# One fp32 decoder chain on one core: first chunk in three weight slots, small loads reordered, modulation slots and slot splits placed anew

**Profiler page.** The page is one execution under the profiler, slowest core; times in us unless marked ns, Lnnn a source line. Parts: engine busy times, 40 slices in busy tenths (PEclk is TensorE's granted clock), DMA queues, the critical chain, the costliest instruction groups (busy, mean ns, idle before and its releaser), DMA issues.

```text
span 1627.6 us, 19797 instructions
## 1 busy us (share of the span) xinstructions
PE 1488.7 (91%) x7242; PEld 1217.9 (75%) x7243; DVE 1234.3 (76%) x1687; ACT 914.7 (56%) x1180; POOL 4.2 (0%) x16
## 2 busy tenths in 40 slices
PE   6899989998999987988899998958799999999995
PEld 5788877786788876866788887736688788878884
DVE  4767898667668886767777875794588988888887
ACT  6546653447555644455433334555377776787774
POOL 0000000000000000000000000000000000000000
PEclk9999999999999999999899998988699999999998
DMA  8454457773344464652567683212288788889882
GB/s 331 181 211 161 172 219 273 304 263 130 130 179 183 157 256 182 251 188 78 208 257 265 236 313 124 104 52 78 80 313 314 303 337 294 316 304 333 308 317 97
DMA packets 54264, 358.16 MB, mean 220 GB/s; under 512 B 7088, under 2 KB 8112, under 8 KB 13360
## 3 DMA queue, kind: packets, MB, share of 16 engines
q1 hardware_dynamic: 51392, 353.47, 58.4%
q0 software_dynamic: 144, 2.10, 0.3%
q10 hardware_dynamic: 2656, 1.64, 0.3%
HBM read 356.13 MB, written 1.05 MB: 219 GB/s over the span
## 4 chain that ended last, share of the span: by engine, by line
PE 68%; DVE 17%; ACT 6%; issue 5%; DMA 2%; ACTq 0%; PEldq 0%; DVEq 0%; PEld 0%; SPq 0%
PE ps L422 20%; PE ps L424 20%; PE ps L423 19%; DVE wlo L1361 6%; PE ps L808 2%; ACT whi L951 2%; DMA rw<-router_dram 2%; DVE tok L1513 1%; PE ps L533 1%; DVE tok L1934 1%; PE ps L579 1%; PE ps L514 1%; DVE acc L1384 1%; DVE attn_scratch L1601 1%; ACT attn_scratch L1100 1%
## 5 line engine op out<-in xcount | busy, mean ns | idle before, releaser
L1361 DVE TENSOR_TENSOR wlo<-raw,whi 128x2048 fp32r<-128x2048 f32 (+1 forms) x303 | 651.1, 2171 | 179.3 <-ACT whi L951 166.8
L951 ACT ACTIVATE whi<-raw 128x2048 fp32r<-128x2048 f32 (+1 forms) x303 | 546.7, 1822 | 267.9 <-PE ps L424 265.7
L422 PE MATMUL ps<-whi,xhi 128*128 128x512 f32 (+3 forms) x1360 | 536.9, 395 | 25.4 <-DVE wlo L1361 16.4
L424 PE MATMUL ps<-whi,xlo 128*128 128x512 f32 (+3 forms) x1360 | 525.1, 386 | 0.0
L423 PE MATMUL ps<-wlo,xhi 128*128 128x512 f32 (+3 forms) x1360 | 524.7, 386 | 0.0
L422 PEld LDWEIGHTS ps<-whi,xhi 128*128 128x128 f32 x1360 | 259.3, 191 | 85.9 <-issue 19.2
L424 PEld LDWEIGHTS ps<-whi,xlo 128*128 128x128 f32 x1360 | 258.7, 190 | 52.5
L423 PEld LDWEIGHTS ps<-wlo,xhi 128*128 128x128 f32 x1360 | 259.6, 191 | 47.6
L422 PE MATMUL ps<-whi,ahi 128*128 128x512 f32 x440 | 178.7, 406 | 12.8 <-DVE wlo L1361 12.8
L423 PE MATMUL ps<-wlo,ahi 128*128 128x512 f32 x440 | 175.3, 398 | 0.0
L424 PE MATMUL ps<-whi,alo 128*128 128x512 f32 x440 | 175.3, 398 | 0.0
(11 more groups left out here) (247 smaller groups left out, 1168.4 us busy)
## 6 DMA issues: line engine op xcount, KB each, us to landing
raw<-stream_dram SPq DMA_DIRECT2D x318, 1024.0 KB, 5.2
raw<-stream_dram SPq DMA_DIRECT2D x30, 512.0 KB, 4.2
attn_scratch<-toep_dram POOLq DMA_DIRECT2D x1, 2048.0 KB, 9.5
raw<-stream_dram SPq DMA_DIRECT2D x2, 528.0 KB, 3.9
h<-x_dram SPq DMA_DIRECT2D x1, 1024.0 KB, 5.4
y<-tok SPq DMA_DIRECT2D x2, 512.0 KB, 2.7
head_scratch<-w_s_dram ACTq DMA_DIRECT2D x1, 512.0 KB, 18.4
gates<-fg_dram ACTq DMA_DIRECT2D x1, 512.0 KB, 21.6
```

The costliest lines, as they stand in the source:

```text
L422: pe.matmul(o, xh, wh, start=start, stop=False)
L424: return pe.matmul(o, xl, wh, start=False, stop=stop)
L951: act.activation(whi[:, q % SPL, 0:w], raw[:, s % RAW, 0:w], ACT.Copy).then_inc(sem("hi_done"), 1)
L1361: dve.tensor_tensor(wlo[:, q % SPL, 0:w], raw[:, s % RAW, 0:w], whi[:, q % SPL, 0:w].bitcast(F32), ALU.subtract).then_inc(sem("lo_done"), 1)
```

**Timings so far.**

- Median of 3 runs: 1628.25 us (1626.71 to 1629.65)
- The profiled execution's own time: 1629.31 us
- Its span in the profile: 1627.6 us
- TensorE busy with matmuls: 1488.7 us (91%)
- VectorE busy: 1234.3 us (76%)
- ScalarE busy: 914.7 us (56%)
- Read from memory: 356.13 MB, 219 GB/s over the span

**Reference program.**

```python
def first_block(x, ...):
    for l in range(DEPTH):                       # 2 layers: gMLP, then chunked attention
        if l < N_A_LAYERS:
            h = h + gmlp_mixer(rmsnorm(h, a_norm_g[l]), a_w_in[l], a_v_norm_g[l], a_w_s[l], a_b_s[l], a_w_out[l])
        else:
            ...                                  # kv projection, q projection, attention, output projection
        h = h + conv_ffn(rmsnorm(h, f_norm_g[l]), f_w_in[l], f_conv_w[l], f_conv_b[l], f_w_down[l])
    return rmsnorm(h, final_norm_g)

def ada_modulation(c, w, b):                     # one for each layer of the second stack
    mod = jax.nn.silu(c) @ w + b
    return jnp.split(mod[:, None, :], 6, axis=-1)
```

**Modification.** The first chunk's 8 blocks come in slots of 2, 2 and 4 blocks instead of 4 and 4, and `x` is loaded in two halves, each with its own semaphore. The four rounds that turn and split `x` alternate with the splits of these slots. On ScalarE's queue the positions and the table of rows go first and are waited for by themselves; `vg` has its own semaphore, waited for where it is used; the router's weights (`rw`) go to GpSimd's queue, and TensorE waits for them at the router. ScalarE loads the table of its Identity function ahead of the first data. VectorE's rotary angles come ahead of its next splits. In the stream, two modulation slots move from the end of the first feed-forward part's input product (`up0`) to behind the slots 4 and 5 of the first projection, and those in the two `down` products move from behind slots 1, 3, 5, 7, 9 and 11 to behind 3, 4, 6, 7, 9 and 10. In `convolve`, the split of one more slot goes between the taps and the silu in the last turn but one, and another slot is split ahead of the last turn.

```diff
@@ -93,6 +93,7 @@
 
 
 ADA = 24
+FIRST = [2, 2, 4]
 
 
 class Plan:
@@ -104,13 +105,13 @@
         self.nq = 0
         left = [ADA, ADA]
 
-        def add(widths, layer=None, first=0):
+        def add(widths, layer=None, behind=()):
             for i, w in enumerate(widths):
                 self.kind.append("w")
                 self.width.append(w)
                 self.q.append(self.nq)
                 self.nq += 1
-                if layer is not None and i >= first and i % 2 and left[layer]:
+                if i in behind:
                     n = ADA - left[layer]
                     left[layer] -= 1
                     self.kind.append("a")
@@ -121,27 +122,32 @@
         def begin(name):
             self.at[name], self.qat[name] = len(self.kind), self.nq
 
-        def proj(name, n, order=None, kt=KT, layer=None, first=0):
+        def proj(name, n, order=None, kt=KT, layer=None, behind=(), first=None):
+
             begin(name)
-            add([k * w for _, w in chunks_of(n, order) for k in slots_of(kt, w)], layer, first)
+            parts = [slots_of(kt, w) for _, w in chunks_of(n, order)]
+            if first:
+                parts[0] = first
+            add([k * w for (_, w), ks in zip(chunks_of(n, order), parts) for k in ks], layer, behind)
 
         def expert():
             add([SLOT] * 10 + [SLOT // 2] * 2 + [SLOT] * 5 + [SLOT // 2])
 
-        proj("gmlp_in", 2 * D, G_ORDER)
-        proj("gmlp_out", D, layer=0)
-        proj("up0", 2 * FF, layer=0, first=18)
-        proj("down0", D, kt=FK, layer=0)
-        proj("kv", 2 * D, layer=0)
-        proj("q", D, layer=0)
-        proj("attn_out", D, layer=0)
+        odd = range(1, 22, 2)
+        proj("gmlp_in", 2 * D, G_ORDER, layer=0, behind=(4, 5), first=FIRST)
+        proj("gmlp_out", D, layer=0, behind=odd)
+        proj("up0", 2 * FF)
+        proj("down0", D, kt=FK, layer=0, behind=(3, 4, 6, 7, 9, 10))
+        proj("kv", 2 * D, layer=0, behind=odd)
+        proj("q", D, layer=0, behind=odd)
+        proj("attn_out", D, layer=0, behind=odd)
         proj("up1", 2 * FF)
-        proj("down1", D, kt=FK, layer=0)
+        proj("down1", D, kt=FK, layer=0, behind=(3, 4, 6, 7, 9, 10))
         assert not left[0]
-        proj("e_in", E_IN, E_ORDER, layer=1)
-        proj("e_out", D, layer=1)
-        proj("e_up", 2 * FF, layer=1)
-        proj("e_down", D, kt=FK, layer=1)
+        proj("e_in", E_IN, E_ORDER, layer=1, behind=odd)
+        proj("e_out", D, layer=1, behind=odd)
+        proj("e_up", 2 * FF, layer=1, behind=odd)
+        proj("e_down", D, kt=FK, layer=1, behind=odd)
         assert not left[1]
         proj("o_in", O_IN, O_ORDER)
         proj("o_out", D)
@@ -339,7 +345,8 @@
 
         @block.sync
         def _(sp):
-            sp.dma_start(h[:, :, :], x_in.rearrange("o (t p) d -> p (o t) d", p=P)).then_inc(sem("x_landed"), 16)
+            for t in range(NT):
+                sp.dma_start(h[:, t, :], x_in[0, t * P:(t + 1) * P, :]).then_inc(sem(f"x_landed{t}"), 16)
             sp.dma_start(cols[:, :], cols_in).then_inc(sem("cols_landed"), 16)
             def load(s, i=None, src=None):
                 if s >= RAW:
@@ -403,6 +410,7 @@
 
             g.affine_select(out=window[:, 0:P], in_=window[:, 0:P], compare_op=ALU.is_gt, fill=NEG, base=0,
                             pattern=[[1, P]], channel_multiplier=-1).then_inc(sem("consts"), 1)
+            g.dma_start(rw[:, :, :], rw_in.rearrange("(k p) e -> p k e", p=P)).then_inc(sem("rw_landed"), 16)
 
 
             g.wait_ge(sem("h_added"), 4)
@@ -425,14 +433,14 @@
 
             chunk_n = [0]
 
-            def product(width, kt, xh, xl, tiles=NT, i=None, at_slot=None, early=False, mid=None, after=None):
+            def product(width, kt, xh, xl, at_slot=None, early=False, mid=None, after=None, parts=None):
 
                 pr_ = chunk_n[0] % 2
                 chunk_n[0] += 1
                 if T.n.get("acc", 0) > 1:
                     pe.wait_ge(sem("acc_free"), T("acc", 1))
                 k0 = 0
-                parts = slots_of(kt, width)
+                parts = parts or slots_of(kt, width)
                 for j, n in enumerate(parts):
                     if at_slot is not None:
                         at_slot(j, k0 + n)
@@ -653,10 +661,19 @@
 
 
             pe.wait_ge(sem("consts"), 1)
-            pe.wait_ge(sem("x_landed"), 16)
-            tail(h)
-            x_ready()
-            proj(W)
+            for t in range(NT):
+                pe.wait_ge(sem(f"x_landed{t}"), 16)
+                for k in range(4):
+                    m = pe.transpose(trb(k // 2)[:, k % 2, t * P:(t + 1) * P], h[:, t, k * P:(k + 1) * P], ident[:, :])
+                    if t and k % 2:
+                        m.then_inc(sem("tr"), 1)
+                        T.up("tr")
+            two(h, 2)
+
+            def blocks_ready(j, k):
+                pe.wait_ge(sem("x_ready"), T.up("x_ready", FIRST[j] // 2))
+
+            product(W, KT, xhi, xlo, at_slot=blocks_ready, mid=lambda j: None if j else two(h, 3), parts=FIRST)
             pe.wait_ge(sem("ws_landed"), 16)
             for g in range(KT):
                 m = pe.transpose(ps[:, 4 + g // 4, (g % 4) * P:(g % 4 + 1) * P], ws[:, g, :], ident[:, :])
@@ -669,6 +686,7 @@
                     pe.wait_ge(sem("vn_ready"), NT)
                     pe.wait_ge(sem("wsT_ready"), 2)
                     pe.wait_ge(sem("acc_free"), 3)
+                    pe.wait_ge(sem("ada_taken"), 1)
                     for g in range(KT):
                         pe.matmul(ps[:, (0, 1, 4, 5)[g // 2], (g % 2) * S:(g % 2 + 1) * S].rearrange("p (t c) -> p t c", t=NT),
                                   wsT[:, g, :], TB[:, :, g * P:(g + 1) * P], start=True, stop=True).then_inc(sem("spatial"), 1)
@@ -783,6 +801,7 @@
             norm_tail(TA)
             pe.wait_ge(sem("tr_free"), T("tr"))
             pe.wait_ge(sem("acc_free"), T("acc"))
+            pe.wait_ge(sem("rw_landed"), 16)
             for t in range(NT):
                 for k in range(KT):
                     m = pe.matmul(ps[:, 5, t * NE:(t + 1) * NE], xT_c[:, k, t * P:(t + 1) * P], rw[:, k, :],
@@ -925,13 +944,11 @@
         @block.scalar
         def _(act):
             T = Tally()
+            act.dma_start(posi[:, :], pos_in).then_inc(sem("rows_landed"), 16)
+            act.dma_start(rows[:, :], rows_in.to_broadcast([P, R_END])).then_inc(sem("rows_landed"), 16)
             act.dma_start(ws, ws_in.rearrange("o g i j -> i (o g) j")).then_inc(sem("ws_landed"), 16)
-
+            act.dma_start(vg, vg_in.to_broadcast([P, D])).then_inc(sem("vg_landed"), 16)
             act.dma_start(gates[:, 0, :], fg1_in.to_broadcast([P, D])).then_inc(sem("fg1_landed"), 16)
-            act.dma_start(vg, vg_in.to_broadcast([P, D])).then_inc(sem("consts_landed"), 16)
-            act.dma_start(rows[:, :], rows_in.to_broadcast([P, R_END])).then_inc(sem("consts_landed"), 16)
-            act.dma_start(posi[:, :], pos_in).then_inc(sem("consts_landed"), 16)
-            act.dma_start(rw[:, :, :], rw_in.rearrange("(k p) e -> p k e", p=P)).then_inc(sem("consts_landed"), 16)
             pos = [0]
             used = [0]
 
@@ -1005,8 +1022,8 @@
                     m = act.activation(dst[:, t], src[:, t], func, scale=st[:, 6 + t:7 + t])
                 return m
 
-            def take_scaled(dst, func=ACT.Copy):
-                chunk()
+            def take_scaled(dst, func=ACT.Copy, slots=2):
+                chunk(slots)
                 by_tile(dst, next_pair(), func).then_inc(sem("acc_free"), 1)
 
             def take(dst, func=ACT.Copy, w=W, scale=1.0, heads=None):
@@ -1052,7 +1069,7 @@
                         act.wait_ge(sem("tr"), T("tr", -1))
                     by_tile(ab, next_pair(), ACT.Copy).then_inc(sem("tok_ready"), 1)
 
-                def convolve(j):
+                def convolve(j, between=lambda: None):
                     act.wait_ge(sem("tr"), T.up("tr"))
 
                     act.wait_ge(sem("conv_used"), T("conv_used"))
@@ -1062,6 +1079,7 @@
                         m = act.activation(conv[:, f, :], ps[:, 6 + f // 2, (f % 2) * S:(f % 2 + 1) * S], ACT.Identity,
                                            scale=sc, bias=bi)
                     m.then_inc(sem("conv_a"), 1)
+                    between()
                     act.wait_ge(sem("conv_b"), T.up("conv_b"))
                     act.activation(sg, conv[:, 2:4, :], ACT.Silu).then_inc(sem("silu"), 1)
                     T.up("conv_used")
@@ -1069,8 +1087,8 @@
                 evac(first=True)
                 for j in range(n - 1):
                     evac()
-                    convolve(j)
-                split(used[0] + SPL)
+                    convolve(j, (lambda: split(used[0] + SPL)) if j == n - 2 else lambda: None)
+                split(used[0] + SPL + 1)
                 convolve(n - 1)
 
             def evac_gated(m):
@@ -1130,12 +1148,17 @@
 
             T.up("conv_used")
 
```

(47 more changed lines are left out.)

**Estimate beforehand.** TensorE was taken as busy for 91% of the span, standing still where the change acts only for late weights. Gains of 5.2 + 2 + 3 + 5.5 + 2.5 + 4.4 = 22.6 us, less about 5 us, gave 1610.5 us (1604 to 1618).

**Effect.** The kernel needs nearly the same time, 0.33% less.

The changed kernel took 1624.17 us (median of 7 runs, 1622.36 to 1625.12), against 1629.65 us for the kernel before on the same chip (1626.71 to 1631.09). The ratio is 0.9967 with a 95% interval of 0.9957 to 0.9977: 5.5 us faster. The forecast was 1610.5 us, with a range of 1604 to 1618 us. The direction was right, the size was not: a gain of 17 to 18 us was expected, and about a third of it came.

A forecast was written before the change was run, and what follows sets the result against it.

The forecast's parts named there:

- 5.2 us of standing still: First stretch: TensorE's wait while VectorE waits for the router's weights ahead of the split ending at 44.56 us; 5.2 us goes.
- about 2 us of slow matmuls: Behind that wait, some eight matmuls at 0.43 us instead of 0.23 us, the first longer still; about 2 us more gained.
- 3 us for an earlier first product: Start: with a split of half the 2.30 us and the table loaded early, the first product starts about 3 us sooner.
- 5 us for new waits in the first projection: First projection: two modulation slots of about 3 us of VectorE move in, normalisation comes nearer the next split; about 5 us off.
- 5.5 us of waits: End of the first convolution part: without a modulation slot ahead of the late split and with splits pulled ahead, 5.5 us goes.
- 2.5 us of slow matmuls: First convolution part: slow matmuls behind the 5.5 us of waits, about 2.5 us, expected to go with them.
- 4.4 us of waits in the second: End of the second convolution part: TensorE's waits for late weights, 4.4 us, expected to go too.
- the rival of the forecast: First projection: VectorE makes TensorE wait twice over, clock falls again, first slots late from crowded loads; 1628 us, no change 0.04.

**Why the prediction was right in its direction and wrong in its size.**

**The cause of the measured gain.** Most of the measured 5.5 us comes from the small loads at the start. All weights come in slots, and for each slot VectorE has to make the rest `wlo` (a split) before TensorE can multiply. The forecast said that VectorE, ahead of its split for the third chunk of the first projection, waited for the load of the router's weights, which took 33 us, and that removing this wait would give TensorE back 5.2 us of standing still and about 2 us of slow matmuls behind it. The place and the mechanism were right, the amount was too high. With only the small loads changed, the kernel took 1625.4 us against 1629.19 us, and the trace ended the gMLP 5.1 us earlier than before, just as it did with the whole change. The rest of the 7.2 us went to a first product that started 0.5 us later in that trace (15.55 us against 15.03 us) and to a wait of 1.1 us for a split further on.

VectorE before, at its first operation behind the load (the last bracket is its idle time and what ended it):

```profile
37.27 0.17 DVE L1671 CAST st<-posi 128x2 f32<-128x2 int32 x1 [10.67 <-DMA rw<-router_dram]
```

Of the 33 us of the load VectorE stood still for 10.67 us. The positions, which it needed there, had landed at 32.3 us, and the router's weights, which it did not need there, at 37.2 us. Without the router's weights in the wait it could have gone on 4.9 us sooner; this estimate, from the times of landing, is nearly all of TensorE's 5.2 us. No run moved one of the loads by itself. The granted clock of that beginning rose from 0.96 to 1.00: before, it was 0.53 in the 4.5 us behind TensorE's idle 5.2 us, nearly all of them at the lower of its two levels (1.2 GHz, against 2.4 GHz). The Trainium skill says on its page "TensorE: Matmul & The Clock Gate" (section "Architectural detail: the array is 16× 32×32, not 1× 128×128") that ScalarE and VectorE work through their queues strictly in order. The trace agrees: nothing behind the wait on VectorE ran until the load had landed at 37.2 us, though ScalarE had its part of the next slot ready at 33.25 us.

**The first chunk in smaller slots.** The forecast counted 3 us for an earlier first product and took off 5 us for new waits in the first projection. The first product did start 2.3 us sooner (12.76 us instead of 15.03 us), but TensorE waited again, 0.7 us for the split of `x` ahead of its third slot and 1.4 us ahead of the second chunk, where VectorE now makes about 4 us of rotary angles (22.79 to 26.98 us) before the next split of weights. The net of all this, and of the two modulation slots that moved into this part, was nothing: the gMLP ended 5.1 us earlier with it, and 5.1 us earlier with the small loads alone. No run took these pieces apart. The forecast's sum for the beginning, 5.2 + 2 + 3 - 5 = 5.2 us, met the measured 5.1 us, but by luck: the 7.2 us came as 5.1 us, and the net loss of 2 us did not come.

**The step that failed: the waits in the convolution parts.** The forecast took 5.5 us of waits and 2.5 us of slow matmuls in the first convolution part, and 4.4 us of waits in the second, as gone, because a modulation no longer stood ahead of the late split and the splits were pulled ahead. Of these 12.4 us the changed kernel got 1.8 us (2.6 us gained in the first part, 0.8 us lost in the second). The forecast also took the 5.5 us for one thing. Of them 1.6 us stood earlier, inside the part's input product, and these went. The 3.9 us at the late split did not: that split was in time, and the next one was late instead. TensorE waited 4.2 us and 4.4 us in the two parts, one slot further on, and the clock fell again behind it, with matmuls of 0.43 us.

**Why: work moved within one stretch of a full engine.** The stretch runs from VectorE's part (the taps) of the last turn but one of the convolution to the split of slot 5 of the product behind it. By its timeline VectorE has there two turns of 5.9 us, four splits of 2.3 us and two modulations of 3.0 us to do, about 27 us. In the same time TensorE has four products of 5.5 us, 22 us by this estimate. In the changed kernel VectorE was busy for 26.00 us of 27.75 us there. In four orders of this work 3 us or more of waiting stayed in each part: 4.2 us and 4.4 us in the two parts of the changed kernel; 3.9 us and 3.8 us with the first modulation moved two slots back, where a stop of VectorE for a result of TensorE (2.94 us) made a part of it; 3.0 us and 3.2 us with one more slot split ahead of the last turn; 4.4 us and 3.5 us with the old order put back. Then 6 us of modulation were taken out of this stretch, from the kernel with one more slot split ahead, and the waits vanished: TensorE was busy for 27.73 us of 27.73 us, at the full clock. The first convolution part gained 9.4 us on the kernel before and the second 6.2 us, so the forecast's 8.0 and 4.4 us were there to be had, but not by another order of the same work. That the amount of VectorE's work is the cause, and not one of these orders, is thus shown; every conceivable order was not tried. The 2.6 us that the changed kernel did gain in the first part came from the two modulation slots moved out of its input product: with the old order put back and only these moved, the part gained 3.3 us.

**By the traces, the new order itself cost something.** With the old order put back in the convolution parts the kernel took 1620.67 us, and its trace ended 2.2 us earlier than that of the changed one. By the runs alone the two can't be parted, since the intervals (0.9934 to 0.9968 and 0.9957 to 0.9977 of the kernel before) overlap. The traces show 0.7 us more in the first part and 0.8 us in the second. The second is the clearer one: in the three traces with the old order (the kernel before, the small loads alone, the old order put back) this part took 202.1 us each time, in that of the changed kernel 202.9 us.

**What the rival of the forecast had right.** The forecast named as the strongest way to no gain that VectorE would make TensorE wait twice over in the first projection and that the clock would fall again. Two waits did come there, but of 2.1 us together, and the granted clock stayed at 1.00. The wait that cost the gain came back because of VectorE too, but in the convolution parts, where the forecast had counted the whole wait as a gain. The mistake was to price a wait by what stood last in front of it. The Trainium skill's page "Perfetto Trace Analysis" (section "Identifying the Most-Contended Engine") advises to optimize the engine with the highest occupancy first, and to judge TensorE by its share of peak FLOPs and by how busy its weight loads are, not by its matmuls. Over the whole span before, that was 76% for VectorE and 75% for the weight loads, which decides little. In the stretch that held the waits it was 26.00 us of 27.75 us for VectorE against 18.76 us for the weight loads.

**What stays open.** The single traces end 7.0 us apart where the medians differ by 5.5 us; the profiled execution of the changed kernel was the fastest of its seven (1622.36 us). About 0.6 us more went in the attention, whose program did not change; that is less than the 2.4 us by which its length differs between traces. Nor was a better place found for the modulation slots: with four of them moved out of the `down` products into the gMLP's output product and the keys' and values' product, the kernel took 1622.44 us against 1630.04 us, because 10.4 us and 3.6 us were lost, against the changed kernel, where they went.

**What to carry to other kernels.**

Before counting a wait as gained, add up what the engine that ends it has to do in that stretch, and set it against what the waiting engine has: if the sum is longer, another order only moves the wait. Moving work out of the stretch helps, but only to a place where the receiving engine has room and no round trip to another engine hangs on it. A wait that joins several small loads in one semaphore costs as much as the last of them, so give each load that is needed early its own.

**What was not expected of the hardware.**

A load of 32 KB took 33 us to land before, as the last of six on ScalarE's queue, and 9 us on GpSimd's queue in the changed kernel, while the large weight loads ran. Issues and their time to landing in the first 30 us of the changed kernel (out, in, engine, operation, count, KB each, us):

```profile
head_scratch<-w_s_dram ACTq DMA_DIRECT2D x1, 512.0 KB, 23.6
head_scratch<-vg_dram ACTq DMA_DIRECT2D x1, 512.0 KB, 26.9
gates<-fg_dram ACTq DMA_DIRECT2D x1, 512.0 KB, 30.0
...
rw<-router_dram POOLq DMA_DIRECT2D x1, 32.0 KB, 9.1
rows<-rows_dram ACTq DMA_DIRECT2D x1, 28.0 KB, 5.9
posi<-positions_dram ACTq DMA_DIRECT2D x1, 1.0 KB, 4.0
```

The same two small loads before, both on ScalarE's queue:

```profile
rw<-router_dram ACTq DMA_DIRECT2D x1, 32.0 KB, 33.0
...
posi<-positions_dram ACTq DMA_DIRECT2D x1, 1.0 KB, 29.1
```

In both traces the loads on ScalarE's queue landed in the order of their issue, with 3 to 4 us between half-megabyte loads. What a small load cost here went with what had been issued ahead of it on the same queue: the 1 KB of positions took 29.1 us as the fifth load and 4.0 us as the first.
